# Byte-addressed expert weight slots and an O step ordered by kind in a hybrid block on eight cores

## The diff under test

The tile `ew` is declared in bytes and read as bf16 through a view. The offsets in `soff_i`, and so the value in `wsel`, are in bytes. `chosen` slices 1024 bytes at the register plus a constant and views them as bf16; the register value is declared to be a multiple of 1024. In the O step the four matmuls with the state `Sb` now come first and the four with `vnew` after them, with one start flag and one stop flag for the whole group in place of one pair for each head.

```diff
-    ew = sb(ex, "ew", [128, GENERAL + NWO * OWN], BF16)
+    ew8 = sb(ex, "ew", [128, 2 * (GENERAL + NWO * OWN)], U8)
+    ew = ew8[:].bitcast(BF16)
...
-        e.iota(soff_i[:, 0, :], [[0, 11], [OWN, NWO]], base=GENERAL, channel_multiplier=0).then_inc(s_fz, 1)
-        e.iota(soff_i[:, 1, 0:NE], [[0, NE // NSLOT], [OWN, NSLOT]], base=0, channel_multiplier=0).then_inc(s_fz, 1)
+        e.iota(soff_i[:, 0, :], [[0, 11], [2 * OWN, NWO]], base=2 * GENERAL, channel_multiplier=0).then_inc(s_fz, 1)
+        e.iota(soff_i[:, 1, 0:NE], [[0, NE // NSLOT], [2 * OWN, NSLOT]], base=0, channel_multiplier=0).then_inc(s_fz, 1)
...
                     for h in range(4):
-                        ob = ps(6 + p, 64, 128 * h + r0)
-                        e.matmul(ob, lhsT=Sb[:, g % 2, 128 * h:128 * h + 128], rhs=qt[:, par, h, c * 64:(c + 1) * 64], start=True, stop=False)
-                        mm = e.matmul(ob, lhsT=vnew[r0:r0 + 64, 128 * h:128 * h + 128], rhs=AT[r0:r0 + 64, par, 64 * (4 * p + h):64 * (4 * p + h) + 64], start=False, stop=True)
+                        e.matmul(ps(6 + p, 64, 128 * h + r0), lhsT=Sb[:, g % 2, 128 * h:128 * h + 128], rhs=qt[:, par, h, c * 64:(c + 1) * 64], start=(h == 0), stop=False)
+                    for h in range(4):
+                        mm = e.matmul(ps(6 + p, 64, 128 * h + r0), lhsT=vnew[r0:r0 + 64, 128 * h:128 * h + 128], rhs=AT[r0:r0 + 64, par, 64 * (4 * p + h):64 * (4 * p + h) + 64], start=False, stop=(h == 3))
...
-            return ew[:, bass.ds(w + (4096 * c + 512 * k), 512)]
+            return ew8[:, bass.ds(w + 2 * (4096 * c + 512 * k), 1024)].bitcast(BF16)
...
-                w = bass.RuntimeValue.of_register_unchecked(place, min_val=0, max_val=GENERAL + OWN * (NWO - 1))
+                w = bass.RuntimeValue.of_register_unchecked(place, min_val=0, max_val=2 * (GENERAL + OWN * (NWO - 1)), guaranteed_mod_val=0, out_of_modulus=1024)
```

More of the change, by code:

```diff
@@ L9 @@
 I32 = mybir.dt.int32
+U8 = mybir.dt.uint8
 ALU = mybir.AluOpType
```

## The program it belongs to

```python
for l in range(DEPTH):                      # DEPTH = 1, D_MODEL = 1024, BATCH = 8, SEQ = 2048
    h = rms_norm(x, mix_norm_g[l])
    proj = h @ w_in[l]
    y_a = short_conv_mixer(...)             # gated convolution, 8 groups of 64
    y_b = gated_deltanet(...)               # 4 heads of 128, chunks of 64
    x = x + concat([y_a, y_b]) @ w_out[l]
    h = rms_norm(x, ffn_norm_g[l])
    x = x + hier_moe(h, ...)                # 4 groups x 8 experts, top group, then top 2
return rms_norm(x, final_norm_g)

# one chunk of the delta rule
v_new = u_i - einsum('bhck,bhkv->bhcv', w_i, state)
o_i = einsum('bhck,bhkv->bhcv', qd_i, state) + einsum('bhcj,bhjv->bhcv', a_i, v_new)
state = state * exp(gl_i) + einsum('bhck,bhcv->bhkv', kd_i, v_new)

# one block of 128 tokens of an expert (w_gate, w_up: 1024 x 512, w_down: 512 x 1024)
a = xblk @ w_gate[e]
b = xblk @ w_up[e]
return (silu(a) * b) @ w_down[e]
```

## The kernel as it stood

| | before |
|---|---|
| device time, median of 3 (us) | 1303.86 (1297.03 to 1312.15) |
| profiled execution: its own span on the slowest core (us) | 1327.5 (cores: 1305.8 to 1327.5) |
| TensorE matmul busy (us, share) | 1053.3 (79%) |
| VectorE, ScalarE busy | 48%, 47% |
| DMA queue with conversion (q0), share of the 16 engines | 66.4% |
| other DMA queue (q1) | 24.6% |
| further-block gate and up matmuls, line 1162, x512 | 172.5 us, 431 ns each |
| further-block down matmuls, line 1179, x256 | 81.5 us, 377 ns each |
| first-block down matmuls of the same width, line 1132, x256 | 65.4 us, 378 ns each |
| O step matmuls, lines 1031 and 1032, x128 each | 26.8 and 26.4 us |
| DMA share of the stretch 300 to 560 us (dense stage) | 0.97 |

### Profiler output for the unedited kernel

How to read it: one execution, slowest core, us unless ns; L and a number is a source line. 1 busy time by engine, 2 the same in 40 slices (tenths; PEclk the granted TensorE clock), 3 DMA queues, 4 the chain that set the end, 5 groups by cost and what they waited for, 6 DMA issues and landing times.

```text
span 1327.5 us, 31855 instructions; the slowest of 8 cores (1305.8 to 1327.5 us)
## 1 busy us (share of the span) xinstructions
PE 1053.3 (79%) x9889; PEld 658.6 (50%) x9889; DVE 636.6 (48%) x1414; ACT 618.4 (47%) x1174; POOL 400.1 (30%) x552
## 2 busy tenths in 40 slices
PE   2789788767888987977783399988988888898964
PEld 2466556445565655655541245544444444455521
DVE  0686675964685865887564312222222212222238
ACT  1587676844775755757452123222222222222447
POOL 5434132331142211332212523433433333333100
PEclk9898878979787987998796699998988888999988
DMA  8979778999799999999699179999999999999778
GB/s 195 182 127 141 102 167 109 115 130 129 118 145 100 129 145 115 129 111 146 106 217 177 44 171 226 234 232 228 226 227 223 222 224 227 227 230 219 257 219 325
DMA packets 58314, 232.28 MB, mean 175 GB/s; under 512 B 17632, under 2 KB 18080, under 8 KB 39088
## 3 DMA queue, kind: packets, MB, share of 16 engines
q0 software_dynamic: 32496, 127.00, 66.4%
q1 hardware_dynamic: 24944, 103.21, 24.6%
q10 hardware_dynamic: 720, 0.04, 0.0%
HBM read 520.35 MB, written 85.22 MB: 456 GB/s over the span
## 4 chain that ended last, share of the span: by engine, by line
DMA 44%; PE 25%; issue 11%; ACT 9%; DVE 8%; another core or an unknown queue 1%; POOL 1%; DVEq 1%; ACTq 0%; SPq 0%; POOLq 0%
DMA Ys_scr<-Yx,sidx 26%; PE psum L932 7%; DMA x_scr<-xt 6%; DMA H_scr<-h2b 3%; PE psum L1162 3%; DMA xs<-x_blk 2%; PE psum L998 2%; DMA ew<-w_all,widx 2%; DMA win<-w_in_r 2%; PE psum L1050 1%; DMA xt<-x_tok 1%; PE psum L1179 1%; DMA ab_s<-dtb 1%; ACT ew L1493 1%
## 5 line engine op out<-in xcount | busy, mean ns | idle before, releaser
L932 PE MATMUL psum<-hT,win 128*128 128x256 bf16 x1792 | 253.6, 305 | 32.5 <-DVE hT L1579 10.2
L932 PEld LDWEIGHTS psum<-hT,win 128*128 128x128 bf16 x1792 | 189.6, 109 | 80.3 <-issue 39.9
L1162 PE MATMUL psum<-ew,xoT 128*128 x512 | 172.5, 431 | 57.7 <-DVE Yx L1938 32.0
L1162 PEld LDWEIGHTS psum<-ew,xoT 128*128 128x128 bf16 x512 | 53.2, 104 | 168.3 <-issue 164.7
L1655 DVE SCALAR_TENSOR_TENSOR acc<-raw,dcw_s,acc 128x256 f32<-128x256 f32 x288 | 129.5, 517 | 14.7 <-ACT acc L1337 14.6
L1938 DVE CAST Yx<-psum 128x512 bf16<-128x512 f32 x32 | 22.1, 692 | 151.0 <-DMA Ys_scr<-Yx,sidx 106.0
L1179 PE MATMUL psum<-ew,hmT 128*128 x256 | 81.5, 377 | 2.8 <-DVE hmT L1917 0.6
L1922 DVE TENSOR_TENSOR hmid<-sil,psum 128x512 bf16<-128x512 f32 x32 | 22.0, 687 | 112.2 <-remote 91.7
L1911 DVE TENSOR_TENSOR hm<-osil,psum 128x512 bf16<-128x512 f32 x32 | 22.0, 687 | 105.6 <-PE psum L1162 100.6
L1500 ACT ACTIVATE osil<-psum 128x512 f32<-128x512 f32 x32 | 19.1, 597 | 114.4 <-PE psum L1162 108.9
L834 POOL DMA_INDIRECT Ys_scr<-Yx,sidx x32 | 32.1, 1002 | 132.2 <-DVE Yx L1938 118.4
(11 more groups left out here) (344 smaller groups left out, 2163.4 us busy)
## 6 DMA issues: line engine op xcount, KB each, us to landing
ew<-w_all POOLq DMA_DIRECT2D x51, 1024.0 KB, 25.5
Wb_scr<-w_all POOLq DMA_DIRECT2D x45, 1024.0 KB, 21.8
ew<-Wb_scr SPq DMA_DIRECT2D x45, 1024.0 KB
xs<-x_blk SPq DMA_DIRECT2D x8, 1024.0 KB, 11.1
xt<-x_tok SPq DMA_DIRECT2D x16, 512.0 KB, 21.5
x_scr<-xt SPq DMA_DIRECT2D x16, 512.0 KB, 18.8
ew<-x_scr SPq DMA_DIRECT2D x16, 512.0 KB
ew<-Ys_scr SPq DMA_DIRECT2D x32, 256.0 KB, 8.5
```

The costliest lines, as they stand in the source:

```text
L932: mm = e.matmul(ps(bk, TB, TB * j), lhsT=win[:, i0 + j, kc, :], rhs=hT[:, par, kc, :], start=(kc == 0), stop=(kc == 7))
L1162: mm = e.matmul(ps(bk), lhsT=xoT[:, kc, :], rhs=chosen(w, c, kc), start=(kc == 0), stop=(kc == 7))
```

## On the chip

Change in run time: -0.56%.

The kernel after takes 1300.18 us (median of 19 runs, 1296.65 to 1309.01). The ratio is 0.9944 with a 95% interval of 0.9923 to 0.9965: a gain of 0.56%, between 0.35% and 0.77%. On the 1303.86 us known at first that is 7.3 us (1303.86 x 0.0056), where 11 us had been forecast. The ratio compares fast executions alone; the plain medians stand 10.8 us (0.82%) apart, outside its interval, and the executions of before spread over 23 us where those of after spread over 12, so the size of the gain is less certain than the interval says.

A forecast was written before the change was run, and what follows sets the result against it. DMA transfers were taken to bound most of the expert stage, TensorE only about four late blocks, and TensorE to be part of the dense chain. 1304 - 6 (late blocks) - 5 (O step) = 1293 us; range 1277 to 1305, 8 in 10.

The forecast's parts named there:

- the share of the O step that counts: Dense stage: 32 O steps give back some 15 us of TensorE time, a third of it counted, 4 to 5 us.
- the blocks at the end that pay in full: Expert stage, 1215 to 1275 us: TensorE sets the pace for about four blocks, 4 x 1.6 = 6 us gained.
- the 1304 us that the sum starts from: Whole kernel: the time before the change, from which 6 and 5 us were subtracted.
- Where TensorE doesn't set the pace, nothing is gained: Expert stage, 850 to 1185 us: DMA engines busy throughout, so a faster TensorE only waits longer; little gain there.
- the 32 us of my working: Middle of the expert stage: one scatter after another makes the chain of waits, some 32 us for two blocks.
- the first blocks: Expert stage: the first four blocks are TensorE-bound, but their gain runs into the same transfers; counted as nearly nothing.
- Time off each dynamic matmul: Expert stage: 60 to 70 ns off each of 24 register-addressed matmuls, about 1.6 us in a block.
- The sum: Whole kernel: 1304 - 6 - 5 = 1293 us, from the last expert blocks and the dense stage's O step.
- The fear that the throttle would take the gain back: Whole kernel: saturated DMA queues swallow gains, a lower clock for denser matmuls costs some 5 us: 1309 us; slower by over 1% 0.05.

The follow-up runs named there:

- the two kernels with light weight loads: The kernels before and after, each loading only a quarter of the weight columns into the fixed slots for experts 4 to 31: 1265.69 and 1192.09 us.

## Afterwards

### Why the prediction had the mechanism right and the size of its terms wrong

**The main cause.** The kernel became only 0.56% faster, though each of 32 further blocks sheds 2.3 to 2.5 us of TensorE time (16 matmuls 5.14 to 3.62 us, 8 matmuls 2.70 to 1.89 us), 75 us or more in all. The middle of the expert stage is held by DMA, above all by the weight loads: the DMA share of the stretch 850 to 1185 us is 1.01 before and after. With the fixed-slot loads of 28 of 32 experts cut to a quarter, the old and the new kernel stand 73.6 us apart (1265.69 and 1192.09 us, one execution each). In the whole kernel the byte slots alone give a ratio of 0.9952, about 6 us of 1325, and about 5 us of that show behind the last transfer: 52.2 us to the end of the last block instead of the 57.3 us of a kernel with the old slots on the same chip. The O step alone gives 0.9977, about 3 us. The product is 0.9929, inside the interval of the whole change (0.9923 to 0.9965).

**The step that failed.** It is the sizing of the terms, in three places that are taken up below: the share of the O step that counts (5 us in the sum, 3.0 measured), the blocks at the end that pay in full (four counted, two found, which a larger saving per block made good), and the 1304 us that the sum starts from (1311 over more executions).

**Where TensorE doesn't set the pace, nothing is gained: right.** I said that in the middle of the stage a faster TensorE only waits longer. Its waits grew, it was busy for 260 us of 335 where it had been 288, and a pair of blocks took 32.9 us where it had taken 33.4 (the 32 us of my working is the length of one transfer, not of a pair). With the byte slots alone the middle was 2.5 us shorter than with the O step alone (474.5 and 477.0 us), less than the cores differ among themselves. I had counted nearly nothing for the first blocks, which TensorE paces; whether any of this 2.5 us is theirs stays open.

**Time off each dynamic matmul: too small.** I took 60 to 70 ns, 1.6 us in a block. It was 97 ns and 2.33 us by the durations of the groups, 104 ns and 2.50 us from start to start, all of the excess over a fixed address: such a matmul now starts every 216 ns, a fixed-address one every 215. The trace counts 2272 register instructions for 768 matmuls before and 768 after, so two of three went, and the one that is left costs nothing that shows.

**Four blocks at the end that turn it into time: too many.** They gave 0.84, 2.57, 2.47 and -1.14 us, as the distances between the starts show (before 14.61, 14.25, 14.18, 13.50; after 13.77, 11.68, 11.71, 14.64). The first comes out of a wait on DMA with a granted clock of 0.59 over its first 5 us (0.66 before), between the two levels of 1.2 and 2.4 GHz, and its 16 matmuls take 5.72 us, as they took 5.65 before. The Trainium skill says in "TensorE: Matmul & The Clock Gate", What's actually happening, that "the default state is throttled, and activity releases the throttle"; the trace agrees, with 0.59 after 7.71 us of idle time and 1.00 five microseconds on. The last block waits for ScalarE, which makes 32 scaled copies of the identity for the combining stage ahead of its part of the values that the down matmuls read. These take 9.4 us in both kernels, so a faster TensorE only reaches that wait sooner: it waits 3.88 us and not 1.70. The four distances add up to 4.7 us, where 4 x 1.6 had been counted as 6. The whole byte-slot part measured 6.4 us (4.1 to 8.6), so the 6 us of the forecast came out by luck: too small a saving per block and too many blocks that pay cancelled.

**The O step: the share that counts was too large.** I took 15 us off TensorE and counted a third, 4 to 5 us. It took off 20 us (32 steps of 1.07 us became 0.44 us), and about 3 us came of it (0.9 to 5.2 by the interval), some 15%. Nor is it the transfers that swallow the rest: with the weight conversions and the weight loads cut to a quarter and the DMA share at 0.4, the new order gave 4.2 us, uncertain by 3, in the mean of all cores. I had taken the third from the look of the chain, with no wait behind an O step named; the DMA share of 0.97 in the dense stage says that the DMA engines are full there, not that they hide the O step's time. Which engine's work the O step lies beside was not isolated, so why 15% and not a third counts stays open.

**The sum.** 11 us had been forecast, 7.3 us were measured (4.6 to 10.0), short by less than 4 us; the two parts measured alone make 9.4 us, and the plain medians 10.8. The forecast time of 1293 us lies below the measured median of 1300.18 also because the three runs known at first, at 1303.86 us, were on the low side of the 19 (1310.95). The fear that the throttle would take the gain back has something in it, in one place: the mean granted clock in the middle of the stage fell from 0.92 to 0.89, where no cost shows, and in the first block behind a wait it costs what that block would have gained.

### What to carry to other kernels

Before an instruction is made cheaper, find the stretches in which its engine sets the pace, count the units of work in them, and take off the first behind a long wait (low clock) and the last ahead of the next stage (another engine's work). Most of the gain is that product; here 2 of 32 blocks paid in full. A tile addressed by a register is cheapest when the register already holds the unit in which the address is computed, so that one addition is left for each matmul (216 ns apart here, 312 with three register instructions). To see what such a saving could ever be worth, cut the transfers in both kernels and compare those: 74 us here, where the whole change gave 7 to 11, says that the next thing to make smaller is the weight traffic.

### What the runs showed of the hardware

- Three register instructions ahead of a matmul of 512 columns set its pace: 16 of them take 5.00 us to the start of the next group, 312 ns each. With one register instruction it is 3.45 us, 216 ns each, and four at a fixed address start 215 ns apart. The two that went were worth 97 ns.
- Eight small matmuls that alternate between a 128-row and a 64-row tile start 133 ns apart; ordered four and four they take 0.44 us in place of 1.07, 55 ns each. The Trainium skill says in "TensorEngine Tiling (Array Packing)", Key Properties, that a change of the tiling mode drains TensorE; the numbers agree, though no run parts the change of tile from the new start and stop flags and the distance between the two matmuls that write one place.
- After a wait of 7.71 us the granted clock of the next 5 us is 0.59, and after one of 3.27 us it is 0.66. In such a stretch fewer register instructions gain nothing: the 16 matmuls of a block took 5.65 us with three for each and 5.72 us with one. The mean duration of one of these matmuls was 431 ns before and 440 ns after, and 384 and 387 ns in the two kernels with light weight loads, where TensorE hardly waits.
